# Top-k rounds beside the convolution tiles, and the first chunk's decay and key products among the z and transpose products

## The edit

The two raw convolution buffers move from the `IW` tile, where the top-k rounds keep their scores, into `XN`. DVE then does 4 rounds behind each of the convolution tiles 4 to 7 and 3 behind each of 8 to 11, 28 in all; the block of 24 rounds is gone. Four rounds stand between `key_products(0)` and `query_products(0)`, one goes with each level step from 0 to 12, and three with step 13. The first chunk's `gcb` products stand ahead of the `ktok` transposes, `kk` behind them, and `qk` behind the `vtok` transposes; the exponentials of the first decays move ahead of `z` 1 on ACT. On POOL the old `decayed_keys` is split in two, and the first inverse and masks come before the decayed keys.

```diff
+def rounds_beside_conv(m):
+
+    return 0 if m < 4 else 4 if m < 8 else 3
+
+
+def rounds_in_step(n):
+
+    return 1 if n < 13 else 3
...
-    plan += [(("z", 0), "a"), (("gc",), "v")] + [(("rbias",), "v")]
-    plan += [(("ktok", t), "a") for t in range(TB)]
+    pair = lambda nm, c, who="v": [((nm, c, g), who) for g in range(2)]
+    plan += [(("z", 0), "a"), (("gc",), "v")] + [(("rbias",), "v")] + pair("gcb", 0)
+    plan += [(("ktok", t), "a") for t in range(TB)] + pair("kk", 0)
     plan.append((("z", 1), "a"))
-    plan += [(("vtok", t), "a") for t in range(TB)]
+    plan += [(("vtok", t), "a") for t in range(TB)] + pair("qk", 0)
     plan += [(("z", t), "a") for t in (2, 3)]
-
-    pair = lambda nm, c, who="v": [((nm, c, g), who) for g in range(2)]
-    plan += pair("gcb", 0) + pair("kk", 0) + pair("qk", 0) + pair("first", 0, "a")
+    plan += pair("first", 0, "a")
...
-            return IW[:, (m % 2) * 516:(m % 2) * 516 + 515]
+            return XNf[:, 2048 + (m % 2) * 516:2563 + (m % 2) * 516]
...
-            def decayed_keys(c):
+            def gated_decays(c):
                 for g in range(2):
-                    E1, E2 = heads(now("E1", c, g)), heads(now("E2", c, g))
+                    E2 = heads(now("E2", c, g))
                     pool.wait_ge(s["decay_set"], 4 * c + g + 1)
                     pool.tensor_tensor(E2, E2, scal("beta", c, g).unsqueeze(2).to_broadcast([P, 4, P]), ALU.mult)\
                         .then_inc(s["beta_in"], 1)
+
+            def decayed_keys(c):
...
-            pool.wait_ge(s["tok_set"], 8)
-            pool.wait_ge(s["beg_set"], 2)
-            decayed_keys(0)
+            pool.wait_ge(s["beg_set"], 1)
+            gated_decays(0)
             first_inverse(0)
             level_mask(0, 1)
             level_mask(0, 2)
+            pool.wait_ge(s["tok_set"], 8)
+            decayed_keys(0)
             value_rows(0)
...
+                        gated_decays(c + 1)
...
+            decays(0, "E2")
+            decays(0, "E1")
...
-            decays(0, "E2")
-            decays(0, "E1")
...
+                for _ in range(rounds_beside_conv(m)):
+                    topk_round(*rounds[turn])
+                    turn += 1
...
-            dve.wait_ge(s["normed"], 8)
-            turn = 0
-            while turn < 24:
-                topk_round(*rounds[turn])
-                turn += 1
...
             key_products(0)
+            for _ in range(4):
+                topk_round(*rounds[turn])
+                turn += 1
             query_products(0)
...
-                    for _ in range(2):
+                    for _ in range(rounds_in_step(n)):
...
             pe.wait_ge(s["normed"], 8)
+            log_decays(0)
             for t in range(TB):
                 four_transposes(("ktok", t), lambda m: C[:, 4 + m, t * P:(t + 1) * P])
+            both_groups("kk", 0)
             tokens(("z", 1), wslot("z"), 1)
             pe.wait_ge(s["conv_set"], 12)
             for t in range(TB):
                 four_transposes(("vtok", t), lambda m: C[:, 8 + m, t * P:(t + 1) * P])
+            both_groups("qk", 0)
             tokens(("z", 2), wslot("z"), 2)
             tokens(("z", 3), wslot("z"), 3)
...
-            log_decays(0)
-            both_groups("kk", 0)
-            both_groups("qk", 0)
             first_turn(0)
```

More of the change, by code:

```diff
@@ L850, in _, with decays @@
             conv_silu(11)
+            def decays(c, nm):
+                for g in range(2):
+                    act.wait_ge(s["clip_set"], 4 * c + 2 * g + (1 if nm == "E2" else 2))
+                    act.activation(now(nm, c, g), now(nm, c, g), ACT.Exp, scale=-1.0 if nm == "E2" else 1.0)\
+                        .then_inc(s["decay_set"], 1)
             act.wait_ge(s["gate_e"], 1)
@@ L902, in gate_gap @@
                     act.activation(GATES[EARLY_GATES[step[0]]], ps[BANKS][:, :], ACT.Copy).then_inc(s["gate_took"], 1)
[L904 to L908, removed]
             def inverse_turned(name, dst):
@@ L1199, in normalize, with topk_round @@
                    .then_inc(s["normed"], 1)
+            def topk_round(b, r):
+                src = scores(IS, b) if r == 0 else scores(IW, b)
+                link(dve.max(out=st[:, 24:32], in_=src))
+                link(dve.match_replace(out=scores(IW, b), in_to_replace=st[:, 24:32], in_values=src, imm_value=FAR))
+                if r == NKEEP // 8 - 1:
+                    link(dve.tensor_tensor(scores(IW, b), scores(IW, b), scores(IS, b), ALU.is_equal))
+                    link(dve.tensor_scalar(scores(IW, b), scores(IW, b), NEG, None, ALU.mult))
+            rounds = [(b, r) for b in range(1, TB) for r in range(NKEEP // 8)]
+            turn = 0
             for m in range(12):
@@ L1733, in used, with log_decays, begin_pair, both_groups @@
                 pe.sem_inc(weights_used, 1)
+            def log_decays(c):
+                for g in range(2):
+                    b = begin(("gcb", c, g))
+                    for hh in range(4):
+                        row = scal("g", c, g)[:, hh:hh + 1].to_broadcast([P, 64])
+                        mm(b[0:64, hh * P:hh * P + P], row, sq[:, M_UPPER, :])
+                        mm(b[64:P, hh * P:hh * P + 64], row, sq[:, M_UPPER, 64:P])
+                        ins = mm(b[64:P, hh * P + 64:hh * P + P], row, sq[:, M_UPPER, 0:64])
+                    end(ins)
+            def begin_pair(nm, c):
+                return [begin_at((nm, c, g), g) for g in range(2)]
+            def both_groups(nm, c):
+                b = begin_pair(nm, c)
+                key = lambda g, hh, t0, n: C[64 * g:64 * g + 64, 4 + hh, c * P + t0:c * P + t0 + n]
+                query = lambda g, hh, t0, n: C[64 * g:64 * g + 64, hh, c * P + t0:c * P + t0 + n]
+                for hh in range(4):
+                    at_ = hh * P
+                    if nm == "kk":
+                        for g in range(2):
+                            mm(b[g][0:64, at_:at_ + 64], key(g, hh, 0, 64), key(g, hh, 0, 64))
+                            mm(b[g][64:P, at_:at_ + 64], key(g, hh, 64, 64), key(g, hh, 64, 64))
+                        ins = [mm(b[g][64:P, at_ + 64:at_ + P], key(g, hh, 64, 64), key(g, hh, 0, 64)) for g in range(2)]
+                    else:
+                        for g in range(2):
+                            mm(b[g][0:64, at_:at_ + P], key(g, hh, 0, 64), query(g, hh, 0, P))
+                        ins = [mm(b[g][64:P, at_ + 64:at_ + P], key(g, hh, 64, 64), query(g, hh, 64, 64)) for g in range(2)]
+                end_pair(ins)
             pe.wait_ge(rows_in, 64)
@@ L1876, in _ @@
             hd = lambda ap, hh: ap[:, hh * DH:(hh + 1) * DH]
[L1878 to L1906, removed]
             def by_halves(b, low, high, rhs):
```

## The computation

```python
# mixer a: every query keeps its n_keep = 128 best admissible keys (T = 512 tokens, blocks of 128 queries)
logits = jnp.einsum('bqhd,bsd->bqhs', qi_b, ki32)
score = jnp.einsum('bqh,bqhs->bqs', wi_b, jax.nn.relu(logits)) * idx_scale
score = jnp.where(causal[None], score, -jnp.inf)
_, sel = lax.top_k(score, n_keep)
...
# mixer b: causal convolution of width 4 and SiLU, q and k l2-normalised, then the gated delta rule in chunks of 64
y = sum(xp[:, j:j + S] * w[j] for j in range(CONV_WIDTH)); qkv = jax.nn.silu(y)
...
gc = jnp.cumsum(g, axis=-1)
decay = jnp.where(tri_incl, jnp.exp(gc[..., :, None] - gc[..., None, :]), 0.0)
lmat = jnp.where(tri_strict, jnp.einsum('nbhid,nbhjd->nbhij', kb, k) * decay, 0.0)
a_qk = jnp.einsum('nbhid,nbhjd->nbhij', q, k) * decay
```

## The kernel as it stood

| what | value |
|---|---|
| median of 3 runs | 1053.48 us |
| lowest and highest | 1052.52 and 1057.99 us |
| the profiled execution's own time | 1052.2 us |
| its span | 1050.4 us |
| PE busy | 923.5 us (88%) |
| DVE busy | 492.9 us (47%) |
| ACT busy | 334.8 us (32%) |
| POOL busy | 151.2 us (14%) |
| share of the last-ending chain: PE / DVE / DMA / ACT | 78% / 12% / 3% / 3% |
| of it DVE L1248 and L1247 (top-k rounds) | 2% and 2% |

### One profiled run, no edit

How to read it: one execution, slowest core, us unless ns; L and a number is a source line. 1 busy time by engine, 2 the same in 40 slices (tenths; PEclk the granted TensorE clock), 3 DMA queues, 4 the chain that set the end, 5 groups by cost and what they waited for, 6 DMA issues and landing times.

```text
span 1050.4 us, 15376 instructions
## 1 busy us (share of the span) xinstructions
PE 923.5 (88%) x5885; PEld 457.5 (44%) x5885; DVE 492.9 (47%) x1034; ACT 334.8 (32%) x659; POOL 151.2 (14%) x147
## 2 busy tenths in 40 slices
PE   4999999999999499897989799999993699999970
PEld 1454444344345465565656444444553233333420
DVE  2167735458877576675434431012226434343415
ACT  0433313334442145331453400000321234443422
POOL 0011101000000551141511000000000233333210
PEclk9999999999999799899999999999995799999995
DMA  9966544420200000002000334224604389998206
GB/s 277 371 230 209 174 130 150 160 72 9 81 1 0 2 3 2 1 2 82 2 2 2 114 128 160 80 80 133 207 40 181 117 303 310 315 307 313 68 26 246
DMA packets 92478, 133.64 MB, mean 127 GB/s; under 512 B 9252, under 2 KB 66796, under 8 KB 91896
## 3 DMA queue, kind: packets, MB, share of 16 engines
q1 hardware_dynamic: 84544, 122.81, 34.1%
q0 software_dynamic: 4608, 8.40, 2.3%
q10 hardware_dynamic: 3256, 1.47, 0.5%
HBM read 128.47 MB, written 12.58 MB: 134 GB/s over the span
## 4 chain that ended last, share of the span: by engine, by line
PE 78%; DVE 12%; issue 3%; DMA 3%; ACT 3%; POOL 1%; SPq 0%; ACTq 0%; DVEq 0%; POOLq 0%; PEldq 0%
PE ps L1682 73%; DVE IW L1248 2%; DVE st L1247 2%; PE ps L2095 1%; PE ps L1844 1%; PE ps L1691 1%; DMA BIG<-in_w_ada 1%; DMA BIG<-in_w_in 1%; DVE BIG L1269 1%; PE ps L2117 1%; DVE BIG L1651 0%; DVE BIG L1652 0%; DMA BIG<-token_rows 0%; DMA XN<-xs_rows,order 0%; DVE BIG L1646 0%
## 5 line engine op out<-in xcount | busy, mean ns | idle before, releaser
L1682 PE MATMUL ps<-HT,BIG 128*128 128x512 f32 (+1 forms) x656 | 304.2, 605 | 5.1 <-DMA BIG<-in_w_in 3.0
L1682 PE MATMUL ps<-BIG,HT 128*64 (+1 forms) x832 | 229.2, 603 | 7.5 <-ACT HT L1019 3.5
L1682 PE MATMUL ps<-BIG 64*64 64x64 f32 (+9 forms) x1328 | 182.5, 337 | 28.9 <-DVE BIG L1571 7.7
L1682 PEld LDWEIGHTS ps<-HT,BIG 128*128 128x128 f32 (+1 forms) x656 | 117.6, 189 | 145.9 <-issue 136.4
L1682 PEld LDWEIGHTS ps<-BIG 64*64 64x64 f32 (+3 forms) x1328 | 94.1, 157 | 109.4 <-issue 93.7
L1682 PEld LDWEIGHTS ps<-BIG,HT 128*64 128x64 f32 (+1 forms) x832 | 78.4, 147 | 142.2 <-issue 142.2
L716 POOL DMA_INDIRECT XN<-xs_rows,order x16 | 18.5, 1153 | 316.1 <-DVEq L1598 247.7
L1104 DVE SCALAR_TENSOR_TENSOR IW<-BIG,ccol,IW 128x256 f32<-128x256 f32 x112 | 57.0, 508 | 4.0
L1427 DVE TENSOR_TENSOR BIG<-BIG,ps 128x512 f32<-128x512 f32 x16 | 11.0, 688 | 96.5 <-PE ps L1682 96.5
L726 POOL DMA_INDIRECT token_rows<-XN,home x16 | 41.5, 2592 | 78.3 <-DVE XN L1624 44.6
L1682 PEld LDWEIGHTS ps<-X,BIG 64*64 64x64 f32 x992 | 34.3, 141 | 24.2 <-issue 15.0
(11 more groups left out here) (306 smaller groups left out, 1057.0 us busy)
## 6 DMA issues: line engine op xcount, KB each, us to landing
BIG<-in_w_ada SPq DMA_DIRECT2D x24, 1024.0 KB, 5.8
BIG<-in_w_in SPq DMA_DIRECT2D x12, 2048.0 KB, 9.1
BIG<-in_w_expert_gate SPq DMA_DIRECT2D x16, 1024.0 KB, 5.7
BIG<-in_w_expert_up SPq DMA_DIRECT2D x16, 1024.0 KB, 9.6
BIG<-in_w_expert_down SPq DMA_DIRECT2D x16, 1024.0 KB, 7.9
BIG<-in_w_out SPq DMA_DIRECT2D x2, 2048.0 KB, 7.9
BIG<-token_rows SPq DMA_DIRECT2D x4, 1024.0 KB, 7.9
X<-in_x SPq DMA_DIRECT2D x2, 1024.0 KB, 14.0
```

What stands on the lines that cost most here:

```text
L1682: return pe.matmul(o, a, b, start=first, stop=last)
```

## Forecast, written ahead of the run

It took the kernel before the scan as bound by TensorE except for a 13.84 us hole. A scan start about 14 us later, less 5 us gained in the scan, made 9 us slower: 1062 us, range 1048 to 1073 us.

## On the chip

Run time went up by 1.5%.

The changed kernel takes 1070.85 us (median of 4 runs, 1066.65 to 1071.43) against 1055.74 us (median of 4, 1052.52 to 1058.65): a ratio of 1.0148, with a 95% interval of 1.0113 to 1.0184, so it is slower. Measured again on another occasion, it took 1069.41 us (6 runs) against 1053.00 us (11 runs), a ratio of 1.0160 (1.0136 to 1.0184).

What follows compares the result with a forecast made beforehand.

Steps and rivals of the forecast that it cites:

- main cause: Beside the convolution: rounds of about 31.5 us against some 9 us of free VectorE time end the tiles about 22 us later.
- The start of the scan: Scan start: about 14 us later, from late gate arithmetic, products before the scan and bank waits, with the hole gone.
- The hole of 13.84 us before the scan: Before the scan: PE idles 13.84 us while VectorE ends 24 top-k rounds and first decays are made; the change removes this.
- 22 + 4 - 14 = 12 us: Ahead of the scan: 22 us later tiles plus 4 us of products, less the 14 us hole, give 12 us.
- the 4 us: Before the scan: gcb, kk and qk products, counted as 4 us added behind the z products.
- 3 us of waits on banks: Before the scan: kk and z 1 take gcb's banks, which VectorE reads late; an estimated 3 us wait.
- The scan's gain of 5 us: In the scan: rounds fall from 24 to 16, winning likelier 7 us, less 2 us at step 13: 5 us gained.
- The price of the three rounds at level step 13: Scan, step 13: its three rounds give 2 us back of what fewer rounds win.
- The way to the other side: Beside the convolution: rounds fill VectorE's waits, delay only 10 us, hole vanishes, scan gains 10 us: 1043 us; faster by over 0.5%: 0.2.

## Review

### Why the prediction was right or wrong

The prediction was 1062 us, slower by about 9 us, in a range of 1048 to 1073 us. Measured were 1070.85 us, slower by 15.1 us. Direction and main cause held; the size was short. The start of the scan was forecast 14 us late and came 17.5 us late; the scan was forecast to gain 5 us, and in the two traces of the changed kernel it lost 3.1 us and gained 0.4 us.

**Main cause, as forecast: VectorE was already nearly full beside the convolution.** The prediction put 31.5 us of rounds against about 9 us of free DVE time and got a tile end 22 us late. It came at 331.92 us instead of 309.78 us, 22.1 us late. (The row that it read, busy for 49.31 of 60 us, leaves 10.7 us; that only 9.4 us of it were filled was met, not derived.) With the 28 rounds left out alone, the changed kernel took 1045.45 us, ratio 0.9929 (0.9904 to 0.9953), and with only 16 there and 12 more under the z products, where DVE has room, 1054.26 us, ratio 1.0002 (0.9985 to 1.0019). TensorE can only put z 0 ahead of the late gate arithmetic; its waits beside the tiles' norms, put down to ScalarE, grew from 2.5 to 9.2 us (one of them 5.75 us), and it stood idle for 10.97 us ahead of gc.

**The hole of 13.84 us before the scan goes away: right.** In the changed kernel the first inverse follows z 3 after 0.30 us of idle time. With the early products alone undone the kernel took 1075.20 us, with a hole of 8.18 us back, though its scan started only 0.7 us later: the early products pay for most of what they save with waits and slower products.

**"22 + 4 - 14 = 12 us": the 4 us was a mistake.** The products gcb, kk and qk stood ahead of the scan in both kernels, before the hole, so their work adds nothing. Nor does the sum close: with 3 us of waits on banks 12 us make 15, where 14 was written. The scan's start moved by 17.5 us (358.86 to 376.32 us): 22.1 for the late gates, less 13.8 for the hole, plus 5.1 of new idle time (4.8 of it on banks), makes 13.4 us. Without the false 4 us the forecast had 11 us; that it came within 3.5 us of the measured start was partly luck.

**The term that was missing is the clock.** The other 4 us of those 17.5 us are TensorE's work at the lower level behind the new idle time: for the same 226 products from gc to the first inverse it was busy for 36.06 us instead of 31.85 us. From 330 to 342 us the granted clock was 0.50 (1.2 GHz), and rbias took 3.58 us instead of 1.94 us, gcb 3.68 us instead of 2.08 us; behind the wait for a bank z 1 took 8.12 us instead of 7.64 us. PE had waited 10.97 us just before gc. The Trainium skill, "TensorE: Matmul & The Clock Gate", section "What's actually happening", says that the throttled state is the default and activity releases it; the trace agrees, as these products ran at half speed straight after an idle stretch. An idle stretch of TensorE is thus to be priced with the work behind it, not by its own length.

**The scan's gain of 5 us: its first part near, its last part mis-sized.** The scan up to the wait for the second gate weights became 7.3 us shorter, where 7 us was forecast for fewer rounds; TensorE's idle time fell from 9.7 to 5.7 us. Not all of it is the rounds' doing: about 2 us lie in the first 5 us of the scan, where the kernel before still paid for its hole (from the first inverse to the next chunk's gcb 5.5 us, against 3.5 us after). No run varied the rounds there alone from 24 down.

The price of the three rounds at level step 13 was forecast at 2 us; it was about 7 us. The stretch they stand in grew by 10.1 us in the first trace and 6.9 us in a second one (109.8 to 119.9 and 116.7 us). Of this 4.4 us is one wait of the probabilities' transposes for DVE, which does three 512-wide rounds and the final mask, 7.1 us, between the maxima of the scores and the scaling they wait for. Another 2.6 and 2.5 us lie behind this wait, where the same products took longer at a lower granted clock. The 3.1 us that are left in the first trace lie ahead of the wait, so these rounds didn't cause them. With the rounds moved to steps 0 to 2 this wait was gone, one of 1.1 us came ahead of the transposes of the step before, and behind the place of the old wait only 0.2 us was lost; the stretch took 111.0 us in both traces. Yet in the medians that kernel was only 1.7 us below the changed one measured beside it, which the intervals don't separate, and both its traces are of its fastest executions. The 7 us are shown in the traces; what they are worth in the median is not settled.

**The way to the other side** asked that the rounds fill DVE's waits so that the tiles end only 10 us late. They were late by 22.1 us. It would have taken fewer rounds there: with 16 the delay was 8 us, and the time just came back to that of the kernel before, not to the 1043 us named. In that run's trace the scan's first stretch gained 11.7 us, but the stretch with the three late rounds lost 11.6 us, and the scan started 4.0 us later and not earlier.

### What to carry to other kernels

Before work is put beside a stage "because TensorE bounds it", add up the other engine's busy time in that stage alone: DVE's 47% over the span was 82% here, and what exceeds the rest delays all that follows on that engine. Ask next what TensorE still has to do behind the late result; the z products that had hidden the rounds before now stood behind the gates. With 12 of the 28 rounds moved under the z products, where DVE was busy for only 15 of 44 us, the whole loss was gone. That kernel still had three rounds between the scores' maxima and their scaling, a wait of 4.4 us; no run took both out together, so whether that would be faster than the kernel before is open.

### What the runs showed of the hardware

The mask at the end of a block's rounds took longer where GpSimd was busy. DVE's timeline of the changed kernel at step 13, then GpSimd's of the same kernel, then DVE's mask from a run with step 13's rounds moved to steps 0 to 2, and GpSimd's only row from 500 to 513 us in that run, which ends before the mask:

```profile
528.12 1.63 DVE L1219 TENSOR_TENSOR IW<-IW,IS 128x512 f32<-128x512 f32 x1
529.79 0.83 DVE L1220 TENSOR_SCALAR IW<-IW 128x512 f32<-128x512 f32 x1
```

```profile
527.94 1.26 POOL L674 TENSOR_TENSOR BIG<-BIG,sq 128x512 f32<-128x512 f32 x1
529.16 2.04 POOL L685 TENSOR_TENSOR BIG<-X,sq 128x256 f32<-128x256 f32 x2
```

```profile
508.90 0.69 DVE L1219 TENSOR_TENSOR IW<-IW,IS 128x512 f32<-128x512 f32 x1
509.63 0.43 DVE L1220 TENSOR_SCALAR IW<-IW 128x512 f32<-128x512 f32 x1
```

```profile
506.24 1.42 POOL L685 TENSOR_TENSOR BIG<-X,sq 128x256 f32<-128x256 f32 x2 [15.03 <-PE ps L1698]
```

The two-input operation took 1.63 us instead of 0.69 us, the one-input one 0.83 us instead of 0.43 us. The MATCH_REPLACE8 of 512 stayed at 0.68 us at 527.41 us, also beside GpSimd. The Trainium skill, "GPSIMD Engine Reference", section "Specifications", says that GpSimd shares its SBUF interfaces with VectorE and contends with instructions that have two SBUF inputs or run in a two-port mode. The trace agrees for the two-input one by its numbers; no run here varied GpSimd's work alone.

The same PE work of the scan's last stretch (1548 products) was busy for 101.4 to 110.5 us over the traced executions, at granted clocks of 0.97 to 0.88. Part of this goes with the kernel: without rounds in step 13 it was 101.4 to 103.5 us, with them 103.9 to 110.5 us. But two executions of the changed kernel alone took 107.1 and 103.9 us, so a few us between two single executions are no finding about a kernel.
